# Modulation columns: five of the last place's 24 summed between the second mixer's convolutions, gate-row diagonals of norm 2 behind seven sums

**Profiler page.** One profiled execution on the slowest core, in us unless ns is written; L12 is line 12 of the kernel. 1 busy time (PEld: TensorE's weight loads), 2 busy tenths in 40 slices (PEclk: granted clock), 3 DMA queues, 4 the chain that ended last, 5 costly groups with the idle time before them and its releaser, 6 DMA issues.

```text
span 1246.1 us, 14491 instructions
## 1 busy us (share of the span) xinstructions
PE 1168.0 (94%) x5023; PEld 614.9 (49%) x5023; DVE 737.3 (59%) x1593; ACT 384.5 (31%) x840; POOL 240.6 (19%) x318
## 2 busy tenths in 40 slices
PE   6999899999899999899979999999999999899985
PEld 3566564544565445443335555556666533544332
DVE  0599875433643697543247884557887688643415
ACT  1434443324100103211233643435546310411121
POOL 4534220000100110003127010013334110010511
PEclk9999899999999999899999999999999999999998
DMA  9766203373873673799975342335435699289994
GB/s 378 282 237 203 85 3 133 135 234 137 349 276 118 211 312 135 313 421 424 422 292 222 129 126 69 101 111 156 145 121 163 228 359 417 85 341 422 423 372 179
DMA packets 76616, 288.72 MB, mean 232 GB/s; under 512 B 7662, under 2 KB 19150, under 8 KB 62590
## 3 DMA queue, kind: packets, MB, share of 16 engines
q1 hardware_dynamic: 42128, 185.35, 39.0%
q0 software_dynamic: 16992, 64.77, 14.1%
q10 hardware_dynamic: 17424, 37.67, 8.5%
HBM read 259.33 MB, written 28.43 MB: 231 GB/s over the span
## 4 chain that ended last, share of the span: by engine, by line
PE 60%; DVE 17%; DMA 9%; issue 8%; ACT 5%; SPq 1%; ACTq 0%; POOL 0%; DVEq 0%; POOLq 0%
PE bank L650 14%; PE bank L848 8%; DVE arena L2137 5%; PE bank L670 5%; PE bank L1088 4%; DVE arena L2162 4%; PE bank L868 4%; PE bank L1269 3%; DMA ring<-in_moe_gu 2%; DVE arena L2772 2%; PE bank L1124 2%; DMA arena<-in_ada_wT 2%; PE bank L1014 2%; PE bank L1056 1%; PE bank L1116 1%
## 5 line engine op out<-in xcount | busy, mean ns | idle before, releaser
L650 PE MATMUL bank<-hT,ring 128*128 128x384 f32 x896 | 301.6, 497 | 10.6 <-ACT arena L1723 3.9
L650 PEld LDWEIGHTS bank<-hT,ring 128*128 128x128 f32 x896 | 172.0, 194 | 131.8 <-issue 14.7
L670 PE MATMUL bank<-ring,arena 128*128 128x512 f32 (+1 forms) x512 | 172.0, 601 | 1.6 <-DVE arena L2326 1.0
L2137 DVE SCALAR_TENSOR_TENSOR arena<-arena 128x1024 f32<-128x1024 f32 x106 | 141.5, 1335 | 20.2 <-DMA arena<-in_ada_wT 12.6
L2162 DVE SCALAR_TENSOR_TENSOR arena<-arena,par 128x388 f32<-128x388 f32 x160 | 108.1, 679 | 53.3 <-ACT arena L1723 48.4
L670 PEld LDWEIGHTS bank<-ring,arena 128*128 128x128 f32 (+1 forms) x512 | 71.7, 193 | 92.1 <-issue 86.6
L848 PE MATMUL bank<-arena,hT 128*64 128x512 f32 (+2 forms) x384 | 101.2, 605 | 0.8 <-issue 0.8
L1269 PE MATMUL bank<-hT,ring 128*128 128x384 f32 x256 | 96.3, 501 | 2.1 <-ACT arena L1971 2.1
L1522 POOL DMA_DIRECT2D arena<-in_ada_wT x74 | 39.8, 539 | 227.9 <-DVE arena L2137 220.5
L1650 POOL TENSOR_TENSOR arena<-arena 128x192 f32<-128x192 f32 x64 | 42.8, 698 | 209.4 <-PE bank L1302 154.5
L2844 DVE TENSOR_TENSOR arena<-arena 128x1024 f32<-128x1024 f32 x32 | 41.7, 1304 | 35.8 <-ACT arena L2028 35.8
(11 more groups left out here) (448 smaller groups left out, 1655.1 us busy)
## 6 DMA issues: line engine op xcount, KB each, us to landing
arena<-in_moe_gu SPq DMA_DIRECT2D x50, 1024.0 KB, 17.4
arena<-in_ada_wT POOLq DMA_DIRECT2D x74, 512.0 KB, 6.9
arena<-in_moe_dn SPq DMA_DIRECT2D x28, 1024.0 KB, 16.3
ring<-in_b_w_in SPq DMA_DIRECT2D x40, 512.0 KB, 3.7
ring<-in_a_w_in SPq DMA_DIRECT2D x32, 512.0 KB, 7.2
ring<-in_moe_gu SPq DMA_DIRECT2D x14, 1024.0 KB, 18.7
arena<-acs_rows ACTq DMA_DIRECT2D x32, 384.0 KB, 3.5
yg<-arena ACTq DMA_DIRECT2D x18, 512.0 KB, 8.4
```

Of the source, the lines that this page charges most:

```text
L650: last = mm(keys[j][1][:, 0:T], w[:, k, P * j:P * j + P], hT[:, 4 * half + k, :], start=half == 0 and k == 0, stop=half == 1 and k == 3, s ...
L670: last = mm(keys[t][1][p:p + tokens.shape[1], :], tokens, w[:, j, :], start=k == 0, stop=k == KE - 1, skip_group_check=True)
L2137: ins = ve.scalar_tensor_tensor(out=products, in0=column_slot(i), scalar=1.0, in1=rows[:, v, :], op0=ALU.mult, op1=ALU.mult, accum_out=mod ...
```

**Timings so far.**

- median of 3 runs: 1248.85 us (1248.57 to 1251.35)
- the profiled execution: 1247.82 us, span 1246.1 us
- TensorE matmuls: 1168.0 us busy (94%)
- VectorE: 737.3 us busy (59%)
- ScalarE: 384.5 us busy (31%)
- GpSimd: 240.6 us busy (19%)
- L2137, multiply-and-sum, its two largest groups: 141.5 and 44.1 us on VectorE
- L2162, convolution taps: 108.1 us on VectorE
- loads of `ada_wT`: 512.0 KB each, 6.9 us to landing
- share of the chain that ended last: TensorE 60%, VectorE 17%, DMA 9%

**Reference program.**

```python
mp = (silu(c_ctx) @ ada_w[i] + ada_b[i]).reshape(6, D_MODEL)
ms = (silu(c) @ ada_w[i] + ada_b[i]).reshape(-1, 6, 1, D_MODEL)
hp = xp * (1.0 + mp[1]) + mp[0]
hs = xs * (1.0 + ms[:, 1]) + ms[:, 0]
...
ys, _ = _ssd_mixer(_grid_to_cols(hs), *wb, state_ssd[:, j])
xs = _layer_norm(ALPHA * xs + ms[:, 2] * ys, ln_w[i, 0], ln_b[i, 0])
fs = _hier_moe(xs * (1.0 + ms[:, 4]) + ms[:, 3], *wm)
xs = _layer_norm(ALPHA * xs + ms[:, 5] * fs, ln_w[i, 1], ln_b[i, 1])

# in _ssd_mixer
xbc = silu(_dwconv(proj[..., E_B:2 * E_B + 2 * gn], conv_w, conv_b))
```

**Modification.** Nine tiles (1 to 9) instead of four (6 to 9) have a sum behind their convolution. The last place has 19 sums instead of 24, and the second pair of diagonals of norm 2 comes behind seven of them instead of twelve.

```diff
-        COLUMNS = (18, 3, 27, 8, 24)
+        COLUMNS = (18, 3, 27, 13, 19)
...
                 conv(c, b_pre[:, c % 4, :], b_cbuf[:, c % 3, :], lambda j: b_cw(j, w), "conv_ready")
-                if 6 <= c < 10:
+                if 1 <= c < 10:
                     summed(3, 1)
                 if c == 10:
                     biased(1, 16, 24)
...
             diagonals(2, (0, 1))
-            summed(4, 12)
+            summed(4, 7)
             diagonals(2, (2, 3))
             summed(4, 2)
```

**After the run.** Change in run time: +0.28%.

The changed kernel took 1252.99 us (median of 13 runs, 1251.17 to 1255.77), the kernel before, in the same rounds, 1249.99 us (13 runs, 1246.49 to 1253.59). The ratio is 1.0028, with a 95% interval of 1.0018 to 1.0038, so the change costs about 3.5 us (0.0028 x 1250; by the two medians 3.0 us). The profiled execution has a span of 1250.4 us beside 1246.1 us. The number and busy time of TensorE's matmuls are the same (5023, 1167.6 us beside 1168.0).

The account below looks back on a forecast made before the run. TensorE was taken to set the pace, almost without a gap around the second mixer's input projection. 9.0 us lost there less 5.5 us gained later gave +3.5 us, so 1252.4 us, range 1249 to 1256 us.

Parts of the forecast that it names:

- the relief of the DMA engines: Output projection: five 512 KB loads fewer should let the last output slab land in time, an estimated 1 us gained.
- the first term: Second mixer's input projection: five added sums on VectorE make the next projection begin about 9 us later.
- The stop at the step times' turn: Second mixer's projection: four sums bring the step times' product 8.0 us later, so TensorE stands still about 7.5 us.
- The fifth sum and tile 9: Behind convolution 9: fifth sum uses up some 2 us of slack before TensorE turns tile 9; 8.9 us lost in all.
- Nothing gives it back in between: Behind the second mixer's projection: TensorE sets the pace, so nothing returns the 9 us before the output projection.
- The gate rows: Second pair of diagonals comes 12.7 us earlier, removing TensorE's 3.11 us stop and 1.57 us of slow rows: 4.7 us.
- Where VectorE's relief went: Before the norm behind the output projection: the rest of VectorE's relief ends in a wait for the mean squares.
- The way to the other side: Norm behind output projection waits on 24 sums, starts up to 12.7 us earlier: about 1245 us; faster by over 0.3%: 0.08.

**Why the prediction was right, and where a step of it was not.**

The prediction was 3.5 us slower (1252.4 us, range 1249 to 1256) as 9.0 us lost in the projection less 5.5 us won before the norm. Measured were +3.5 us by the ratio of 1.0028 and 9.45 - 5.06 us in the traces. The way and the size held, and both terms came out near. Below them four steps failed or were mis-sized: TensorE's second wait (for tile 9), how early the diagonals come, where VectorE's saved time goes, and the relief of the DMA engines. That the first term fits so well is partly luck.

**Main cause.** VectorE's 12.7 us for five sums were put ahead of results that TensorE waits for, in a stretch where TensorE has little other idle time and nothing gives the loss back. With these five sums cut to 8 of 1024 elements, and every load and wait kept, the kernel took 1244.3 us beside 1249.5 (ratio 0.9962); with them whole the ratio is 1.0028. The difference is the cost of their place, 8 us by the ratios and 9.4 us by TensorE's mark behind the next projection (754.17 beside 744.80 us).

**The stop at the step times' turn: right.** TensorE turns (transposes) the step times' rows in the middle of the projection, once VectorE has finished their product. The prediction said that four sums less 2.1 us of VectorE's idle time would bring the product 8.0 us later and stop TensorE for about 7.5 us. The product came at 716.82 us, 7.4 us later; VectorE had begun the stretch (L2722) 0.55 us earlier in this profile, 685.15 us beside 685.70, so the 8.0 us hold. TensorE's stop was 6.20 us: the 64 matmuls in front of it took 23.65 us instead of 22.45, so it came later to the turn. The turn stood 6.92 us later. (Beside this term stood that VectorE has gaps only from the seventh pair on, which the 2.10 us counted here contradict.)

**The fifth sum and tile 9: missed, and hidden by another term.** Behind the sixth pair TensorE turns two x tiles, the second of which is tile 9. The prediction reached 8.9 us by saying that TensorE would wait once more, for tile 9's SiLU at that turn, and named no cost of the clock. There was no such wait: tile 9 was ready at 741.59 us, and TensorE came at 743.19. What filled the gap was the clock: behind the 6.20 us stop the granted clock averaged 0.67 over 10 us, and 64 matmuls took 23.52 instead of 20.88 us. Without these 2.6 us TensorE would have come at about 740.6 us and waited some 0.8 us for tile 9, and the next projection would have begun about 7.6 us late (an estimate: 9.45 - 2.64 + 0.77). So it is partly luck that the measured 9.45 us lie so near to 8.9. A bound by tile 9 exists all the same: with all nine sums behind the step times' product there was no stop at the step times' turn and 9.9 us of stops at the x tiles. The slow clock behind a short stop had been read and priced at the gate rows (1.57 us) and belonged into this term too.

**Nothing gives it back in between: right.** From the cached state's product (L1225), behind that projection, to the first gate row both kernels took 261.79 us.

**The gate rows: size right, the way to it only half.** TensorE stood before the second four gate-row matmuls until VectorE had written their diagonals. The 3.11 us stop and the 1.57 us of slow rows did vanish. But the diagonals were said to come 12.7 us earlier, well ahead of TensorE; they came at 1017.19 us, 1.2 us after TensorE had begun the four rows in front, because their buffer is free only once the first gate row is spread. VectorE idled 9.68 us for it. The code of `diagonals` shows that wait, and it was overlooked. It does no harm here since five sums had been taken away; with 24 sums in the last place the same move of the diagonals made the kernel slower, 1262.1 us beside 1250.6 (ratio 1.0088), as the norm then waits 10.0 us for the sums.

**Where VectorE's relief went: missed.** It was to end in the wait for the mean squares. That wait became shorter instead (3.20 us beside 4.36), and the relief went into the 9.68 us. Counted from the first gate row, the sums ended 1057.63 - 1015.96 = 41.7 us later, beside 45.9 us before: 4.2 us of the 12.7. With the columns moved and the diagonals left behind twelve sums they ended 29.3 us after that row. So VectorE just became the limit of the norm in the changed kernel (a wait of 0.15 us).

**The relief of the DMA engines, an estimated 1 us: mostly not there in the changed kernel.** The last weight slab of the output projection was to land in time with five loads fewer. With the columns moved and the diagonals left behind twelve sums, TensorE's wait of 0.62 us for it was gone, and the matmuls up to the norm took 41.99 instead of 42.87 us. In the changed kernel they took 42.40 us. Of the 5.06 us won there 4.68 are the stop and the slow rows, and 0.38 us is all the rest.

**The way to the other side, a gain to about 1245 us:** it needed a norm that waits on the sums all along. Before, it did not: with the columns moved alone and the sums done 16.6 us earlier against the gate row (29.3 beside 45.9), the norm came only 1.33 us earlier.

**What to carry to other kernels.**

Work that fills an engine's idle time is free only where the idle time lies ahead of the next result that the bottleneck needs from it: find that result for every place, and sum the filler's time up to it, less the idle time in between. Price a stop of TensorE with the slow matmuls behind it, 2.6 us behind one of 6.2 us here. Before moving a producer ahead, look at what frees the buffer that it writes: past that point its engine only waits, and in a queue that runs in order everything behind waits as well.

**What the runs showed of the hardware.**

A short stop is not always followed by a low clock. TensorE stands for the same 2.07 us in all kernels when it goes over from the projection to the scan (L1269, up to 807.81 us in the kernel before and 820.38 us in the latest). From the tables of windows (columns as above, TensorE alone), the next 10 us in the kernel before and in the one with the diagonals alone moved, which is the same program up to there, in this order:

```profile
810.00:820.00 10.00, 10.00 (x52) 1.00 0.39 118
```

```profile
810.00:820.00 10.00, 10.00 (x42) 0.86 0.26 80
```

The granted clock is 1.00 in one and 0.86 in the other, 52 matmuls beside 42 in the same time. Three of the six later profiles have such a dip, and these three took 263.5 to 265.0 us to the first gate row, the others 261.8. The Trainium skill ("TensorE: Matmul & The Clock Gate", "What's actually happening") says that the number of slow matmuls at a start varies between runs of one kernel; here that varies behind one and the same wait. The first 16 matmuls behind it took 5.40 us in the kernel before and 7.09 us with the diagonals alone moved, 1.7 us more. That profile had a second such dip behind a wait of 1.5 us (L1252, at about 968 us): the granted clock was 0.68 from 970 to 975 us, beside 1.00 in the kernel before, and cost the other 1.5 us of its 3.3. So a single profile can be 1.7 to 3.3 us longer by the clock, beside an effect of 3.5 us, and marks within the trace told the theories apart better than spans.

The column loads of the GpSimd queue and the weight slabs of the SyncE queue were both late in the same stretch: with 17 sums left behind the diagonals, VectorE waited 8.4 us for columns and TensorE 4.1 us for a slab, at over 400 GB/s. With five column loads fewer there, and the diagonals where they were, the slab wait of 0.62 us of the kernel before was gone. The Trainium skill ("Trainium Kernel Development and Optimization", "Key Constraints") says that the DMAs of all these queues run on the same 16 engines and interleave. The trace agrees: from 1020 to 1060 us the busy share of the 16 engines is 1.02 with both kinds of load under way.
